# Six half chunks of a modulation matrix placed ahead of the second layer's first projection

## The diff under test

Chunks 16, 17 and 18 (six half chunks) leave the steps t = 0, 1 and 2 of the second layer's `heads`. PE computes them at the end of `dense_mixer`, after the sum of squares and before the first projection. In `stream` their six units now stand right behind the unit cu of the second layer, ahead of cg. So the last of the six is issued when the slot of cu is released. The split of cu moves from behind the eight tiles of h to between them: ACT writes its `wH` after tile 3 of `hH`, DVE its `wL` after tile 3 of `hL`.

```diff
+GAP = range(GROUPS[2][0], GROUPS[2][0] + 3)
...
-        def mod_stream(group):
+        def mod_stream(group, part=None):
 
-            for g in range(*GROUPS[group]):
+            for g in range(*GROUPS[group]) if part is None else part:
...
                 stream.append((name, layer, i, [(0, ksplit(w_in[layer])[:, :, at:at + w])]))
+                if layer == 1 and name == "cu":
+                    mod_stream(2, GAP)
             for n in range(4):
                 if n == SPL:
-                    mod_stream(layer + 1)
+                    mod_stream(layer + 1, [g for g in range(*GROUPS[layer + 1]) if g not in GAP])
...
# PE, heads
-                    mod_half_chunk(*head_unit(layer, t, 0))
+                    gap = head_unit(layer, t, 0)[0] in GAP
+                    if not gap:
+                        mod_half_chunk(*head_unit(layer, t, 0))
                     pe.wait_ge(p_ready[layer], t + 1)
                     if t % 2 and t < 2 * MH - 1:
                         scores(t // 2 + 1)
-                    mod_half_chunk(*head_unit(layer, t, 1))
+                    if not gap:
+                        mod_half_chunk(*head_unit(layer, t, 1))
...
# PE, end of dense_mixer
                 norm_sum(1, 0, range(KT - 3, KT))
+                pe.wait_ge(x2_ready, 5)
+                for g in GAP:
+                    mod_half_chunk(g, 0)
+                    mod_half_chunk(g, 1)
...
# ACT, norm
                     if first and k in AFTER_TILE:
                         high_to(AFTER_TILE[k])
+                    if layer == 1 and i == 0 and k == 3:
+                        high_to(place["cu", 1, 0] + 1)
...
# DVE, norm
                         if layer == 0 and i == 0 and k - 2 in AFTER_TILE:
                             low_to(AFTER_TILE[k - 2])
+                        if layer == 1 and i == 0 and k == 5:
+                            low_to(place["cu", 1, 0] + 1)
```

## What the kernel has to compute

```python
def ada_modulation(cond, w_mod, b_mod):
    return jnp.split(jax.nn.silu(cond) @ w_mod + b_mod, 6, axis=-1)
...
    for layer in range(DEPTH):
        need_ctx = layer < DEPTH - 1
        sh1, sc1, g1, sh2, sc2, g2 = [m[:, None, :] for m in ada_modulation(c, w_mod[layer], b_mod[layer])]
        csh1, csc1, cg1, csh2, csc2, cg2 = ada_modulation(c_ctx, w_mod[layer], b_mod[layer])
        px = modulate(rmsnorm(x, norm1_g[layer]), sh1, sc1) @ w_in[layer]
        pc = modulate(rmsnorm(xc, norm1_g[layer]), csh1, csc1) @ w_in[layer]
        m_lat, m_ctx = mlstm_mixer(px, pc, b_gate[layer], mlstm_norm_g[layer], need_ctx)
        x = x + g1 * merge_heads(px, m_lat, ...)
        ...
        hx = modulate(rmsnorm(x, norm2_g[layer]), sh2, sc2)
        x = x + g2 * channel_mixer(hx, layer, ...)
```

## Baseline

| what | before |
|---|---|
| median of 3 runs | 1788.34 us |
| the profiled execution, its span | 1787.8 us, 1786.0 us |
| busy PE, DVE, ACT (share of the span) | 95%, 65%, 51% |
| chain that ended last, share of PE | 90% |
| granted TensorE clock, mean | 0.97 |
| 721.60 to 729.00 us: PE busy, granted clock | 0.37 us, 0.85 |
| 729.00 to 733.00 us | 4.00 us, 0.50 |
| 733.00 to 737.00 us | 4.00 us, 0.93 |
| 737.00 to 741.00 us | 4.00 us, 1.00 |
| 838.00 to 890.00 us (heads of the second layer) | 43.58 us, 0.87 |

### Profiler output for the unedited kernel

The page is one execution under the profiler, slowest core; times in us unless marked ns, Lnnn a source line. Parts: engine busy times, 40 slices in busy tenths (PEclk is TensorE's granted clock), DMA queues, the critical chain, the costliest instruction groups (busy, mean ns, idle before and its releaser), DMA issues.

```text
span 1786.0 us, 21846 instructions
## 1 busy us (share of the span) xinstructions
PE 1698.0 (95%) x8301; PEld 1357.0 (76%) x8301; DVE 1155.6 (65%) x1281; ACT 913.9 (51%) x888; POOL 0.2 (0%) x4
## 2 busy tenths in 40 slices
PE   5899989899999999798989999999999999999997
PEld 2689647588888787688487888888888888888885
DVE  3685445622222333693457889798988889798986
ACT  2523532322222223535345677676767677676765
POOL 0000000000000000000000000000000000000000
PEclk8899999999999999899987999999999999999998
DMA  9423593133322223143844979797998979798993
GB/s 350 139 96 116 181 339 114 57 111 95 94 95 94 95 83 95 47 142 119 307 141 145 365 271 385 290 386 296 379 368 307 390 284 384 290 387 310 364 366 116
DMA packets 214016, 401.65 MB, mean 225 GB/s; under 512 B 8096, under 2 KB 80072, under 8 KB 213960
## 3 DMA queue, kind: packets, MB, share of 16 engines
q1 hardware_dynamic: 213568, 400.71, 63.0%
q10 hardware_dynamic: 392, 0.15, 0.0%
HBM read 399.78 MB, written 1.05 MB: 224 GB/s over the span
## 4 chain that ended last, share of the span: by engine, by line
PE 90%; DVE 4%; ACT 2%; DMA 2%; SPq 1%; issue 1%; DVEq 0%; ACTq 0%
PE bank L922 18%; PE bank L552 12%; PE bank L553 12%; PE bank L554 12%; PE bank L926 9%; PE bank L969 9%; PE bank L975 4%; PE bank L696 2%; PE bank L878 2%; PE bank L577 1%; PE bank L896 1%; PE bank L884 1%; PE bank L679 1%; PE bank L591 1%; DMA raw<-in_w_mod_dram 1%
## 5 line engine op out<-in xcount | busy, mean ns | idle before, releaser
L1747 DVE TENSOR_TENSOR wL<-raw,wH 128x2048 fp32r<-128x2048 f32 x264 | 598.2, 2288 | 89.9 <-ACT wH L1270 89.9
L1270 ACT ACTIVATE wH<-raw 128x2048 fp32r<-128x2048 f32 x264 | 504.3, 1918 | 154.1 <-PE bank L926 82.8
L922 PE MATMUL bank<-wH,hTeH 128*128 128x512 f32 x704 | 282.3, 401 | 2.7 <-DVE hTeL L1753 2.7
L1339 DVE TENSOR_TENSOR wL<-raw,wH 128x2048 fp32r<-128x2048 f32 (+1 forms) x67 | 151.2, 2258 | 199.9 <-ACT wH L1031 199.7
L922 PE MATMUL bank<-wH,hTeL 128*128 128x512 f32 x704 | 278.9, 396 | 0.0
L552 PE MATMUL bank<-hH,wH 128*128 128x512 f32 (+1 forms) x592 | 230.1, 389 | 23.7 <-DVE hL L1385 14.1
L553 PE MATMUL bank<-hL,wH 128*128 128x512 f32 (+1 forms) x592 | 229.1, 387 | 0.0
L554 PE MATMUL bank<-hH,wL 128*128 128x512 f32 (+1 forms) x592 | 228.8, 386 | 0.0
L926 PE MATMUL bank<-wL,hTeH 128*128 128x512 f32 x704 | 193.8, 397 | 0.0
L1031 ACT ACTIVATE wH<-raw 128x2048 fp32r<-128x2048 f32 (+1 forms) x67 | 126.1, 1882 | 132.3 <-PE bank L554 124.3
L922 PEld LDWEIGHTS bank<-wH,hTeH 128*128 128x128 f32 x704 | 132.9, 189 | 32.9 <-issue 2.9
(11 more groups left out here) (238 smaller groups left out, 2175.7 us busy)
## 6 DMA issues: line engine op xcount, KB each, us to landing
raw<-in_moe_w_gate_up_dram SPq DMA_DIRECT2D x162, 1024.0 KB
raw<-in_moe_w_down_dram SPq DMA_DIRECT2D x88, 1024.0 KB
raw<-in_w_mod_dram SPq DMA_DIRECT2D x48, 1024.0 KB
raw<-in_w_in_dram SPq DMA_DIRECT2D x22, 1024.0 KB
raw<-in_ffn_w_gate_up_dram SPq DMA_DIRECT2D x44, 512.0 KB
raw<-in_moe_w_gate_up_dram SPq DMA_DIRECT2D x32, 512.0 KB
raw<-in_ffn_w_down_dram SPq DMA_DIRECT2D x11, 1024.0 KB
raw<-in_w_out_dram SPq DMA_DIRECT2D x8, 1024.0 KB
```

The costliest lines, as they stand in the source:

```text
L922: mm(o, hTe[m][:, k, :], w[:, i, :], start=k == 0 and m == 0, stop=False)
L1270: act_fn(wH[:, half, :], raw[:, n % RAW, :], ACT.Copy).then_inc(high_ready, 1)
L1339: V.tensor_tensor(unit_cols(wL, m % SPL, name), unit_cols(raw, at % RAW, name), f(unit_cols(wH, m % SPL, name)), ALU.subtract).then_inc(un ...
L1747: V.tensor_tensor(wL[:, half, :], raw[:, n % RAW, :], f(wH[:, half, :]), ALU.subtract).then_inc(unit_ready, 1)
```

## A guess before measuring

PE was taken to bound both the gap ahead of the second layer's projection and the heads. A 13.3 us later projection start less 4.5 us gained in the heads gave about +9 us: 1797 us, range 1791 to 1804.

## Measured

The kernel now needs 0.79% more time.

The changed kernel takes 1801.67 us (median of 4, 1799.43 to 1803.96) against 1787.26 us before: 1.0079 times as long, 95% interval 1.0066 to 1.0092. That is 14.4 us slower, 4.7 us over the forecast and inside its range of 1791 to 1804. The profiled execution took 1803.96 us, its span is 1802.2 us.

A forecast was written before the change was run, and what follows sets the result against it.

The forecast's parts named there:

- Five fit the gap, the sixth does not: Ahead of the second layer's first projection: five moved half chunks fit PE's 7.03 us idle time; the sixth awaits cu's split.
- cu is split at 736.3 us: In the norm: ACT finishes tile 3 near 732.1, `wH` is there near 734.0 and `wL` 2.29 us later, at 736.3.
- The load takes 4.2 us: Sixth half chunk's 1 MB unit: some 4.2 us from cu's release to landing, 3 us of it data at about 350 GB/s.
- The projection starts 13.3 us later: Second layer's first projection: load landed at 740.5, four matmuls of 0.9 us or more, start about 742 instead of 728.72.
- Little comes back in the first stage, since PE bounded it: First projection stage: tiles nearly all ready after the late start, but PE bound the stage anyway, so little is regained.
- The heads give 4.5 us: Second layer's heads, steps 0 to 2 without six half chunks: gain 4.5 us, perhaps less if PE stays longer at lower clock.
- The strongest way to the other side: Projection at full clock, PE's later waits removed (some 9 us), heads give 7 us: near 1785.5 us; faster given 0.07.

## Looking back

### Why the prediction was right, and where its sizes were off

The main cause of the slowdown is one wait. PE computes the sixth half chunk ahead of the second layer's first projection, and the load of its weights cannot be issued before the unit cu is split, which happens in the middle of the norm. PE idled 15.30 us for it and began the projection at 745.21 us instead of 728.72. A kernel in which no half chunk was moved, but cu was split at the same early place and PE had to wait for the load that this releases, took 1802.61 us, and the changed kernel on the same chip 1802.39 us, against 1789.11 us before the change. The early split without the wait cost 2.9 us (1791.45 against 1788.53 us). Where the matmuls of the sixth half chunk alone were moved behind the first three projection outputs, the stage from the last sums of squares to the matmuls on the gates shrank from 39.89 to 29.26 us (25.73 before the change).

- *Five fit the gap, the sixth does not.* Right: five half chunks ran in 4.50 us and the sixth waited for its load.
- *cu is split at 736.3 us.* Right. It was 738.2 in a trace in which the last sums of squares began 1.9 us later.
- *The load takes 4.2 us.* Too short: 5.09 us from issue to PE's release. The forecast added 3 us of data at about 350 GB/s to 1.2 us ahead of the first data. In the kernel that only waits, the load ran by itself and took 5.30 us, from 736.91 to 742.21: its data moved from shortly before 738 to about 741.3 (an estimate from the rates of the windows of 1 us), so about 0.9 us passed behind the last data, and the forecast had no term for them. The trace of the kernel before shows a 1 MB load of 5.09 us in its own chain of waits, which the forecast did not use. The Trainium skill, "DMA: Bandwidth & Descriptors", section "Anatomy of one DMA — SWDGE (gpsimd) path", has a fit of 2.0 us fixed plus the bytes at 436 GB/s, for transfers that GpSimd issues; as an estimate that is 4.4 us for 1 MB. SyncE issued this one, and the trace's 5.09 us decides.
- *The projection starts 13.3 us later.* Measured 14.6 us (16.49 less the 1.9 us by which this trace was late already). Besides the load, the four matmuls took 1.87 us instead of 0.9: the granted clock was at its lower level (0.50, 1.2 GHz) after the idle time.
- *Little comes back in the first stage, since PE bounded it.* Right: with all tiles ready the first outputs took 12.6 us instead of 13.0 (from the first matmul on h to ACT's reading of the gates). The stage from the last sums to the gate matmuls grew by 14.2 us, and by 14.3 us in a second execution.
- *The heads give 4.5 us.* This is the step that failed, by its size: in the two executions of the changed kernel they gave 0.8 and 2.6 us. Over three executions with steps 0 to 2 empty the heads took 58.57, 56.70 and 61.14 us, mean 58.8; over three with all half chunks 59.34, 57.69 and 59.04, mean 58.7. So on average nothing. The half chunks of step 2 had filled a wait for DVE, which was 2.56 us long without them and 0.62 us with them: these two could bring nothing. Of the 5.2 us that the first execution had won by the read of step 2 it gave 4.4 back up to the read of step 3, mostly at the lower clock: the scores between took 3.54 us instead of 1.99. The forecast had named that danger as "perhaps less" and put no number on it. The place of the empty steps counted in the whole: with the sixth half chunk behind the first three projection outputs, the kernel took 1796.58 us with the early steps empty and 1789.01 us with the late ones empty, and the heads 61.14 and 56.51 us in one execution each.

As measured in the two executions the terms are 14.2 and 14.3 us for the gap and its stage, 1.6 and 0.1 up to the first score, -0.8 and -2.6 for the heads, and their sums 15.0 and 11.8; the medians say 14.4 and 13.3, where the forecast was about 9. So about 1 us of the miss is the load and the clock at the gap, and most of the rest is the gain that the heads did not give.

The strongest way to the other side, that ACT and DVE run ahead and take PE's later waits away, did not happen. The waits behind the first stage are there unchanged: 2.13 us for the reading of f, 2.85 us (2.70 before) for a split, 4.19 us ahead of the heads. The reading of f depends on work that itself starts with the projection, so being early at the norm buys nothing there; for the other two that is likely, not shown.

What stays open is how much of the clock's behaviour in the heads is due to the order of the work and how much to the moment. The two executions of the changed kernel differ by 1.9 us in that stage: from the read of step 2 to that of step 3 the first took 10.75 us and the second 7.79 us, with a granted clock of 0.78 and 0.98 in the 14 us behind the read of step 2. The Trainium skill, "TensorE: Matmul & The Clock Gate", section "What's actually happening", says that the clock is granted by how busy the engine has lately been, and that the point of the rise varies between runs of one kernel. The two traces, of one and the same kernel, agree with the latter: 0.78 and 0.98 in the same stretch.

### What to carry to other kernels

Work that is put into a gap must have its operands there when the gap opens: follow each load back to the release of its slot, and if that release lies inside the gap's own chain, an in-order engine turns the filler into a wait for everything behind it. Here five sixths of the filler fitted and the last sixth, with the early split that its load needed, cost 14 us. Nor did the part that fitted bring a gain that could be measured: with four half chunks in the gap and no early split the kernel took 1788.18 us against 1788.53. Work that is taken out of another place is worth its duration only where no wait stands behind it; ask which wait it had been filling, and what the clock does in the opened hole.

### What the runs showed of the hardware

Less work on TensorE can take as long as more: the heads took 58.57, 56.70 and 61.14 us with six half chunks removed from their first steps and 59.34, 57.69 and 59.04 us with all of them. In two kernels that were alike up to the first score (102.32 and 102.30 us from the gate matmuls), PE's granted clock was 0.66, 0.50, 0.70 and 0.79 in four stretches of 38.5 us where the first steps were emptied, and the stage took 61.14 us; where the last steps were emptied it was 1.00 from step 1 to step 4, and the stage took 56.51 us. Each is one execution. One and the same group of reads (14 matmuls of 129 columns) took 1.83 us at the upper level and up to 3.38 us at the lower one.

A load of 1 MB by SyncE took 5.09 to 5.30 us from its issue to its end in the chain of waits, although data moved at up to 412 GB/s: 5.09 us once in the kernel before and once in the changed one, 5.30 us in the kernel that only waits.
